# Depthwise convolution split over three engines, and layer 1 memory keys as three-pass products

## The edit

Convolution: tiles 0, 2, 4, 6 and 7 stay on VectorE, their running sums in PSUM until the last tap, which writes to SBUF. Tiles 1, 3 and 5 are made as ScalarE products of a row block and a tap's weight, two taps to a step, 16 steps a tile, in two buffers, and GpSimd adds them up, 128x512 at a time. ScalarE makes these steps at fixed places in its program: 27 beside pw1, 5 behind it, 16 beside memk0. Keys: memk1 becomes a split stage; its operand and its weights are split ahead of it on ScalarE and VectorE, whose order of work changes for that. The mean's sum moves to memk1 chunk 0, k-tile 1, the sum of squares to chunk 1, k-tile 5.

```diff
@@ -49,7 +49,7 @@
 BUCKETS = 32
 
 MEMORY = ["memk0", "memv0", "memk1", "memv1"]
-NATIVE = ["pw1", "memk0", "memv0", "memk1"]
+NATIVE = ["pw1", "memk0", "memv0"]
 
 
 COLUMNS = [
@@ -178,7 +178,12 @@
 
 LN_TABLE = 3
 
-BESIDE_PW1 = [13, 12, 11, 11, 11, 2, 12, 0]
+BESIDE_PW1 = [13, 14, 11, 14, 11, 6, 12, 0]
+
+CONV_POOL = [1, 3, 5]
+CONV_STEPS = (TAPS + 1) // 2
+CONV_PRODUCTS = [0, 0, 5, 5, 4, 4, 4, 5]
+CONV_OWN = [kt for kt in range(KT) if kt not in CONV_POOL]
 
 LN_MEAN, LN_SQUARES = 3, 6
 
@@ -306,6 +311,8 @@
         mv0 = phased("mv0", [P, TT, D], 32)
         upad = phased("upad", [P, KT, PAD + T], 40)
         conv = phased("conv", [P, KT, T], 49)
+        conv_part = phased("conv_part", [P, 2, 2, T], 8)
+        conv_sum = phased("conv_sum", [P, 2, 2, T], 12)
         taps = phased("taps", [P, TAPS, KT], 57)
         mu = phased("mu", [P, T], 58)
         relrep = place("relrep", [BUCKETS + 1, 2, G_HEADS, P], F32R, at=hA_at + 8 * KB)
@@ -378,6 +385,11 @@
 
         def col(name, i=0, n=1):
             return cols[:, COL[name] + i:COL[name] + i + n]
+
+        def conv_acc(kt):
+
+            i = CONV_OWN.index(kt) % 4
+            return score[:, i // 2, i % 2, :]
 
         def open_acc(st, c):
 
@@ -541,15 +553,30 @@
                     if after:
                         after(c)
 
-            def split_values():
-
-                st = STAGE["memv1"]
+            def split_keys(name, inside={}):
+
+                st = STAGE[name]
                 for c in range(st.chunks):
                     weights_ready(st, c)
-                    pe.wait_ge(S("memory_kept"), 3 * (KT // 2) + c - 1)
+                    pe.wait_ge(S("memory_kept"), MEMORY.index(name) * (KT // 2) + c - 1)
                     for kt in range(KT):
+                        if (c, kt) in inside:
+                            inside[c, kt]()
                         if c == 0:
                             pe.wait_ge(S("mem_lo"), kt // 2 + 1)
+                        for j in range(2):
+                            w, lo_w = (wsplit[:, c, i, kt * T + j * P:kt * T + (j + 1) * P] for i in range(2))
+                            mm = whole_tile(acc[:, c % 2, j, 0:T], w, lo_w, hA[:, kt, :].rearrange("p (s t) -> p s t", s=2),
+                                            kt == 0, kt == KT - 1)
+                    mm.then_inc(S("chunk_done"), 1)
+
+            def split_values(name):
+
+                st = STAGE[name]
+                for c in range(st.chunks):
+                    weights_ready(st, c)
+                    pe.wait_ge(S("memory_kept"), MEMORY.index(name) * (KT // 2) + c - 1)
+                    for kt in range(KT):
                         w, lo_w = (wsplit[:, c, i, kt * T:(kt + 1) * T] for i in range(2))
                         for tt in range(TT):
                             dst = acc[:, c % 2, tt, 0:T]
@@ -953,10 +980,8 @@
 
             native("memk0", mem_h[0], {kt: (S("mem_h"), kt + 1) for kt in range(KT)}, after=relative_biases)
             native("memv0", mem_h[0])
-            native("memk1", mem_h[1], {kt: (S("mem_h"), KT + kt + 1) for kt in range(KT)},
-                   after=None,
-                   inside={(1, 5): ln_mean, (2, 6): lambda: ln_sum(LN_SQUARES)})
-            split_values()
+            split_keys("memk1", {(0, 1): ln_mean, (1, 5): lambda: ln_sum(LN_SQUARES)})
+            split_values("memv1")
             residual("pw2", hM, {2 * p: [(S("ln_lo"), p + 1)] for p in range(PAIRS)}, "memq0")
             memory_attention(0, hA, mq0, mk0, lambda kt, at, n: mv0[:, kt, at:at + n], prob0, probT0,
                              (S("memory_kept"), 2 * KT), hM)
@@ -1540,8 +1565,37 @@
                 elif c == 5:
                     memory_gain(0, range(KT))
 
+            conv_steps = [(i, kt, n) for i, kt in enumerate(CONV_POOL) for n in range(CONV_STEPS)]
+            made = [0]
+
+            def conv_products(count):
+
+                for i, kt, n in conv_steps[made[0]:made[0] + count]:
+                    if n == 0:
+                        wait("u_ready", kt + 1)
+                        if i >= 2:
+                            wait("conv_pool", i - 1)
+                        dest = conv_sum[:, i % 2, :, :]
+                    else:
+                        m = i * (CONV_STEPS - 1) + n - 1
+                        if m >= 2:
+                            wait("conv_used", m - 1)
+                        dest = conv_part[:, m % 2, :, :]
+                    for tap in range(2 * n, min(2 * n + 2, TAPS)):
+                        u, w = upad[:, kt, tap:tap + T], taps[:, tap, kt:kt + 1]
+                        if tap == 0:
+                            last = nc.scalar.activation(dest[:, 0, :], u, ACT.Identity, bias=col("dw_b", kt), scale=w)
+                        else:
+                            last = nc.scalar.activation(dest[:, tap % 2, :], u, ACT.Copy, scale=w)
+                    last.then_inc(S("conv_made"), 1)
+                made[0] += count
+
+            wait("pad_ready", 1)
             for c in range(KT):
                 glu(c)
+                if c == 2:
+                    wait("consts_loaded", 16 * 5)
+                conv_products(CONV_PRODUCTS[c])
             wait("consts_loaded", 16 * 5)
             for h in range(G_HEADS):
                 last = nc.scalar.activation(relrep[:, 0, h, :], relT[:, h:h + 1].to_broadcast([BUCKETS + 1, P]), ACT.Copy)
@@ -1551,6 +1605,8 @@
             nc.scalar.activation(ada_w[:].rearrange("p a d -> p (a d)"), cact[:], ACT.Sigmoid).then_inc(S("cond_sig"), 1)
             nc.scalar.activation(ident_bf[:], ident[:], ACT.Copy).then_inc(S("ident_bf"), 1)
 
+            conv_products(5)
+
             def copy_biases(c):
 
                 row = rel_rows[:, c, :]
@@ -1559,6 +1615,7 @@
                                      ACT.Copy, scale=float(P) ** 0.5).then_inc(S("rel_copied"), 1)
                 wait("rel_copied", c + 1)
                 act.dma_start(skew_dram[c], row).then_inc(S("skew_stored"), 16)
+                conv_products(4)
                 if c == 3:
                     memory_gain(1, range(KT))
 
@@ -1622,7 +1679,7 @@
                 nc.scalar.activation(rstd[:, 0:1], col("ln_eps"), ACT.Ln).then_inc(S("log_table"), 1)
 
             beside = {
-                (0, 0): lambda: (ln_table(), ln_squares(range(PAIRS)), value_hi(0)),
+                (0, 0): lambda: value_hi(0),
                 (0, 1): lambda: (ln_root(), value_hi(1)),
                 (0, 2): lambda: (ln_silu(0), ln_silu(1), ln_hi(0), value_hi(2)),
                 (0, 3): lambda: (ln_silu(2), ln_hi(1), value_hi(3)),
@@ -1632,11 +1689,23 @@
                 (1, 3): lambda: pw2_hi(3),
             }
             memory_out("memk0", lambda c: mk0[:, 2 * c:2 * c + 2, :], copy_biases)
-            memory_out("memv0", lambda c: mv0[:, :, c * T:(c + 1) * T])
-            wait("skew_stored", 16 * G_HEADS)
-            for p in range(PAIRS):
-                nc.scalar.activation(hA[:, 2 * p:2 * p + 2, 0:T], mem_h[1][:, 2 * p:2 * p + 2, :],
-                                     ACT.Copy).then_inc(S("mem_hi"), 1)
+
+            def memory_operand():
+                wait("skew_stored", 16 * G_HEADS)
+                for p in range(PAIRS):
+                    wait("mem_h", KT + 2 * p + 2)
+                    nc.scalar.activation(hA[:, 2 * p:2 * p + 2, 0:T], mem_h[1][:, 2 * p:2 * p + 2, :],
+                                         ACT.Copy).then_inc(S("mem_hi"), 1)
+
+            def key_hi(c):
+                if c == 0:
+                    memory_operand()
+                if c == 3:
+                    ln_table()
+                    ln_squares(range(PAIRS))
+                split_hi(STAGE["memk1"], c, c)
+
+            memory_out("memv0", lambda c: mv0[:, :, c * T:(c + 1) * T], key_hi)
             memory_out("memk1", spill_at(0), spill_out(0))
             memory_out("memv1", spill_at(1), spill_out(1))
             for i in range(2):
@@ -2239,7 +2308,7 @@
             def conv_taps(n, made):
 
                 for i in range(n):
-                    begun = [kt for kt in range(made) if taps_done[kt] < TAPS][:2]
+                    begun = [kt for kt in CONV_OWN if kt < made and taps_done[kt] < TAPS][:2]
                     if not begun:
                         return
                     kt = begun[i % len(begun)]
@@ -2248,11 +2317,14 @@
                     u = upad[:, kt, tap:tap + T]
                     if tap == 0:
                         wait("u_ready", kt + 1)
-                        ins = V.tensor_scalar(conv[:, kt, :], u, w, col("dw_b", kt), ALU.mult, ALU.add)
+                        if CONV_OWN.index(kt) >= 4:
+                            wait("conv_tile", CONV_OWN.index(kt) - 3)
+                        ins = V.tensor_scalar(conv_acc(kt), u, w, col("dw_b", kt), ALU.mult, ALU.add)
                     else:
 
                         wait("conv_step", latest[kt])
```

(35 more changed lines are left out.)

## The computation

```python
def conformer_conv(h, w_pw1, b_pw1, w_dw, b_dw, ln_g, ln_b, w_pw2, b_pw2):
    u = h @ w_pw1 + b_pw1
    a, gate = jnp.split(u, 2, axis=-1)
    u = a * jax.nn.sigmoid(gate)
    u = lax.conv_general_dilated(              # causal, 31 taps, each channel by itself
        u, w_dw[:, None, :].astype(u.dtype), window_strides=(1,),
        padding=[(CONV_WIDTH - 1, 0)], dimension_numbers=("NWC", "WIO", "NWC"),
        feature_group_count=D_MODEL) + b_dw
    u = jax.nn.silu(layernorm(u, ln_g, ln_b))
    return u @ w_pw2 + b_pw2
...
# memory_cross_attention of layer l, on mem_n = rmsnorm(mem, norm_memsrc_g[l])
k = (mem_n @ w_k).reshape(B, MEM_LEN, MEM_HEADS, MEM_HEAD_DIM)
v = (mem_n @ w_v).reshape(B, MEM_LEN, MEM_HEADS, MEM_HEAD_DIM)
```

## The kernel as it stood

| what | before |
|---|---|
| time, median of 3 runs | 1430.04 us (1430.02 to 1430.22) |
| profiled execution: its own time, its span | 1430.49 us, 1428.7 us |
| TensorE busy | 1404.2 us (98%) |
| VectorE busy | 1117.3 us (78%) |
| ScalarE busy | 691.6 us (48%) |
| GpSimd busy | 32.8 us |
| one conv tap on VectorE (L2255, 128x256), x240 | 99.1 us in all, 472 ns mean |
| a scaled copy on ScalarE (L1524, 128x256), x16 | 6.6 us in all, 497 ns mean |
| a float32 subtraction on VectorE (L2314, 128x512), x4 | 2.5 us in all, 682 ns mean |

### Profiler output for the unedited kernel

One profiled execution on the slowest core, in us unless ns is written; L12 is line 12 of the kernel. 1 busy time (PEld: TensorE's weight loads), 2 busy tenths in 40 slices (PEclk: granted clock), 3 DMA queues, 4 the chain that ended last, 5 costly groups with the idle time before them and its releaser, 6 DMA issues.

```text
span 1428.7 us, 21848 instructions
## 1 busy us (share of the span) xinstructions
PE 1404.2 (98%) x8553; PEld 1242.1 (87%) x8553; DVE 1117.3 (78%) x1668; ACT 691.6 (48%) x900; POOL 32.8 (2%) x21
## 2 busy tenths in 40 slices
PE   9999999999999999999999999999999999999997
PEld 7888998988889888888888988888988889888887
DVE  6999766798767887768887779997577678898664
ACT  2322844555434555545563355554454357556442
POOL 0000000000000000000000000000024100000000
PEclk9999999999999999999999999999999999999999
DMA  7453753355776456525558747757554436476451
GB/s 294 148 177 125 270 195 118 119 206 201 258 265 207 170 203 217 178 96 179 189 202 285 279 171 272 267 194 260 203 203 145 170 98 211 167 280 217 141 179 64
DMA packets 61014, 279.31 MB, mean 196 GB/s; under 512 B 6686, under 2 KB 8159, under 8 KB 36352
## 3 DMA queue, kind: packets, MB, share of 16 engines
q1 hardware_dynamic: 56968, 270.56, 53.8%
q10 hardware_dynamic: 3960, 7.58, 1.5%
HBM read 273.89 MB, written 4.19 MB: 195 GB/s over the span
## 4 chain that ended last, share of the span: by engine, by line
PE 78%; DVE 16%; DMA 3%; ACT 1%; issue 1%; SPq 0%; DVEq 0%; ACTq 0%
PE acc L513 36%; PE acc L515 19%; DVE conv L2255 7%; PE acc L575 3%; PE acc L577 3%; PE acc L576 3%; DMA ada_w<-in_ada 3%; DVE wsplit L1822 2%; PE acc L675 2%; DVE ada_w L2211 1%; PE acc L539 1%; PE stat L760 1%; PE acc L679 1%; PE stat L872 1%; PE score L1111 1%
## 5 line engine op out<-in xcount | busy, mean ns | idle before, releaser
L513 PE MATMUL acc<-hA,wsplit 128*128 128x512 f32 x1664 | 585.9, 394 | 4.2 <-DVE tsum L1836 1.5
L1233 ACT ACTIVATE wsplit<-raw 128x2048 fp32r<-128x2048 f32 (+3 forms) x214 | 381.4, 1783 | 190.9 <-PE acc L515 147.1
L1822 DVE TENSOR_TENSOR wsplit<-raw,wsplit 128x2048 fp32r<-128x2048 f32 (+3 forms) x214 | 455.6, 2132 | 19.3 <-ACT wsplit L1233 19.2
L515 PE MATMUL acc<-hA,wsplit 128*128 128x256 f32 x1664 | 468.9, 282 | 0.0
L513 PEld LDWEIGHTS acc<-hA,wsplit 128*128 128x128 f32 x1664 | 312.4, 188 | 74.2 <-issue 4.3
L515 PEld LDWEIGHTS acc<-hA,wsplit 128*128 128x128 f32 x1664 | 314.4, 189 | 0.4
L513 PE MATMUL acc<-hid,wsplit 128*128 128x512 f32 x648 | 224.9, 392 | 0.0
L515 PE MATMUL acc<-hid,wsplit 128*128 128x256 f32 x648 | 181.1, 280 | 0.0
L1243 ACT ACTIVATE lowp<-acc 128x512 f32<-128x512 f32 (+1 forms) x118 | 69.1, 585 | 200.1 <-PE acc L515 172.1
L513 PEld LDWEIGHTS acc<-hid,wsplit 128*128 128x128 f32 x648 | 121.6, 188 | 26.9
L515 PEld LDWEIGHTS acc<-hid,wsplit 128*128 128x128 f32 x648 | 121.7, 188 | 0.0
(11 more groups left out here) (337 smaller groups left out, 2042.3 us busy)
## 6 DMA issues: line engine op xcount, KB each, us to landing
raw<-in_gu SPq DMA_DIRECT2D x44, 1024.0 KB, 4.9
ada_w<-in_ada SPq DMA_DIRECT2D x144, 256.0 KB, 4.7
raw<-in_up SPq DMA_DIRECT2D x32, 1024.0 KB, 4.9
raw<-in_down SPq DMA_DIRECT2D x32, 1024.0 KB, 5.0
raw<-in_dn SPq DMA_DIRECT2D x32, 704.0 KB, 4.2
raw<-in_pw SPq DMA_DIRECT2D x11, 1024.0 KB, 8.8
raw<-in_memk SPq DMA_DIRECT2D x8, 1024.0 KB, 4.9
raw<-in_memv SPq DMA_DIRECT2D x8, 1024.0 KB, 5.3
```

The lines of the kernel that those rows point to most:

```text
L513: nc.tensor.matmul(dst.rearrange("p (s t) -> p s t", s=2), w, h, start=start, stop=False, skip_group_check=True)
L515: return nc.tensor.matmul(dst[:, 0:T], lo_w, h[:, 0, :], start=False, stop=stop, skip_group_check=True)
L1233: nc.scalar.activation(wsplit[:, slot, 0, 0:elems_of(n)], raw[:, slot, 0:elems_of(n)], ACT.Copy).then_inc(S("w_hi"), 1)
L1822: V.tensor_tensor(wsplit[:, slot, 1, 0:e], raw[:, slot, 0:e], wsplit[:, slot, 0, 0:e].bitcast(F32), ALU.subtract).then_inc(S("w_lo"), 1)
```

## Measured

The edit cost 1.2% of the run time.

The changed kernel takes 1447.86 us (median of 4 runs, 1447.69 to 1448.46) against 1430.13 us for the kernel before on the same chip: ratio 1.0123, 95% interval 1.0111 to 1.0135. It is 17.7 us slower. The profiled execution has a span of 1445.9 us, 17.2 us more than before.

The account below looks back on a forecast made before the run. TensorE was taken as the limit, with one hole waiting for VectorE's last convolution taps. A gain of 10.6 us less 6 us of new stalls and lower clock left 4.6 us: 1425.5 us, range 1418 to 1435 us.

Parts of the forecast that it names:

- ScalarE has room, at 3.5 busy of 20 us.: On ScalarE: it was taken to have room for the 93 convolution products, some 40 us.
- VectorE's taps at 0.4 us each: On VectorE: 93 of 248 tap instructions go, some 37 us at 0.4 us each, so VectorE is done well ahead.
- GpSimd at 1.6 to 2.3 us an addition, ending at 113 to 128 us, with a stall of 1 us ahead of the second layer's keys: Before memk1: 42 full and 6 half additions on GpSimd from some 35 us, with 1 us of stall taken.
- the 117 us that it allowed: Before memk1, near 124 us: folds and splits need about 7 us, so additions ending past 117 us mean a stall.
- Sum of squares: 3 us of wait and 2 us of clock: In memk1: sum needed about 8.6 us in, ready at some 11.5 us; 3 us stall, 2 us lower clock.
- The gain of 10.6 us: Around memk1: 2.4 us of wait, 1.8 us of slow records and 6.4 us of TensorE work could go.
- The split keys' 20.8 us: In memk1: 64 split products at a split stage's pace take 20.8 us, against 27.2 us native.
- The way to the other side: GpSimd at 2.1 us or more per addition, ScalarE delays pw1, memk1 12 us late: about 1437 us; slower, chance 0.22.

## Review

### Why the prediction was wrong

**Main cause.** The changed kernel took 1447.9 us against 1430.1 us because the work put on ScalarE, GpSimd and VectorE beside the first projection made TensorE reach the second layer's keys at 150.0 us and not at 123.4 us: 26.6 us late. Of these, 21.0 us are waits for VectorE and for what it gets from ScalarE: 12.4 us for the relative-bias operands, 5.2 us for chunks of the projection to be taken out of PSUM, 3.4 us for the memory's norm. Most of the rest is the lower clock behind the waits, as where the key chunk behind the longest one took 9.6 us and the next 7.1 us. The key stage itself then took 25.0 us and not 33.5 us, which gives 8.5 us back, and the end came 17.2 us late. Taken apart, with the keys left native the kernel took 1453.7 us, so the moved convolution costs 23.4 us against the kernel before and the split keys give back 5.8 us. With the convolution left on VectorE and the keys split it took 1443.1 us, for the keys then waited 19.8 us for the last tap and the splits behind it.

**"ScalarE has room, at 3.5 busy of 20 us."** This step failed, and it put the delay of the projection at nothing. Room on average isn't room in program order. The 27 steps of products that ScalarE makes beside the projection stand ahead of its gates, which finish the chunks, and of the bias operands that TensorE needs. With two buffers a step comes every 1.41 us, at GpSimd's pace, not at ScalarE's own 0.91 us. VectorE's instruction behind each gate shows the gates' delay, 1.1 us of waits before (first line) and 6.7 us after (groups by line and form):

```profile
L2273 DVE SCALAR_TENSOR_TENSOR upad<-tsum,cols,upad 128x256 f32<-128x256 f32 x8 | 3.8, 480 | 1.1 <-ACT upad L1529 1.1
```

```profile
L2345 DVE SCALAR_TENSOR_TENSOR upad<-tsum,cols,upad 128x256 f32<-128x256 f32 x8 | 5.2, 647 | 6.7 <-ACT upad L1554 6.7
```

The bias operands began at 92.8 us, not at 67.7 us, and TensorE waited 12.4 us for what follows from them. With these operands alone made ahead of the last five steps the kernel took 1442.6 us, 5.3 us less.

**VectorE's taps at 0.4 us each.** The forecast took this pace for all taps and didn't ask which tiles are open together. With tiles 1, 3 and 5 gone, VectorE has a single tile open nearly all the time until 81 us, and each tap waits for the one before: 0.52 us. With tiles 2, 4 and 6 given away in their place the kernel took 1442.3 us, 5.5 us less. The larger number of taps beside the projection, which the forecast passed over, cost 4.5 us (1443.4 us with the old list). That VectorE does less in all, 18.6 us, is true and bought nothing in this kernel: it was relieved behind 120 us and burdened in the projection.

**GpSimd at 1.6 to 2.3 us an addition, ending at 113 to 128 us, with a stall of 1 us ahead of the second layer's keys.** Price, end and place were all off. An addition took 1.29 us, and yet the last one ended at 130.3 us, for GpSimd stood idle some 30 us between its first and last, mostly until ScalarE's next step was made. The key stage didn't wait for it, but by luck: TensorE itself reached that stage only at 150.0 us. On time, at 123.4 us, and with the 7.0 us that the folds and splits took in the kernel with the convolution on VectorE, it would have waited some 14 us, an estimate from these figures. The forecast's own figures don't give 1 us either: with half additions at half price the middle figure ends at 123 us (128 us counts them as full), 6 us or more past the 117 us that it allowed. What GpSimd did cost lay in the projection: with its additions cut to 8 columns the kernel took 1440.5 us, 7.3 us less, and on top of the three changes to tiles, taps and bias operands 1426.8 us, 7.0 us less.

**Sum of squares: 3 us of wait and 2 us of clock.** The wait measured 0.2 us, and no slow stretch follows. The forecast had TensorE ask for the sum 8.6 us into the key stage and get it at 11.5 us. TensorE asked at 10.3 us, since its 26 products up to there take 0.35 us each and the mean's sum stands among them, and got it at 10.5 us. In the best version below, where TensorE is on time, the wait is 0.2 us as well.

**The gain of 10.6 us.** The direction was right, and one term was too large. The wait of 2.4 us and the slow records behind it are gone. The split keys' 20.8 us used the pace of a stage whose products leave two records each; a product of the split keys leaves three, 0.117 us apart, which makes 22.4 us. The whole stage gave 8.5 us. A version that keeps this and mends the rest, with two tiles on GpSimd from the fifth chunk on, took 1423.7 us, and with the bias operands earlier on both engines 1421.0 us, 9.4 us faster than the kernel before (ratio 0.9931, 0.9915 to 0.9948).

**The way to the other side** was named, that ScalarE waits for GpSimd and delays the projection, with the keys 12 us late, 1437 us and a chance of 0.22. The mechanism was the right one in part, for the wrong reason (an addition of 2.1 us or more, where 1.29 us was enough) and too small, for the keys began 26.6 us late. It left out VectorE's chains and taps, which together with the early operands account for 14.1 us (1433.8 us with the three changed).

### What to carry to other kernels

An engine with much idle time can still be the one that delays, if new work is put ahead of something short that others wait for: go through its program in order, give each new piece the pace of its slowest partner (here two buffers and a consumer at 1.41 us), and count when the next old instruction begins. When tiles are shared out, look at what stays: a set of dependent chains needs at least two open at every moment. And the work was unloaded with profit when it began late, nearer to its deadline, and not where it first became possible; here that came together with fewer tiles and earlier operands, and wasn't tried alone.

### What the runs showed of the hardware

- GpSimd's float32 addition of 128x512 took 1.29 us, one every 1.41 us with a wait on the one before. The Trainium skill, "GPSIMD Engine Reference", section 3.1, gives about 2.6 cycles an element at 1.2 GHz for such an addition, from which an estimate for 512 elements is 1.1 us. The trace agrees on the price of an element: the additions of 128x256 took 0.73 us, so 256 elements more cost 0.56 us, 2.6 cycles each at that clock, and some 0.17 us are fixed. VectorE's own of that size took 0.68 us.
- Beside GpSimd, VectorE's additions with two SBUF inputs took 1.75 and 1.57 us, not 0.68, and 0.69 us again once GpSimd's additions were cut short; its taps, with one input in SBUF and the sum in PSUM, stayed at 0.48 us. The Trainium skill, "GPSIMD Engine Reference", section 1, has GpSimd and VectorE share the SBUF interfaces and names VectorE instructions in a 2-port mode or with two SBUF inputs as those that contend. By that rule the trace agrees, the additions slowed and the taps not. So the sums in PSUM should have kept the taps clear of GpSimd, but no run put them back into SBUF beside it.
- A VectorE chain whose every instruction waits for the one before ran at 0.52 us an instruction, two interleaved chains at 0.40 us.
- Behind a wait of 12.4 us TensorE ran at a granted clock of 0.50 (1.2 GHz) with 6 records in 2 us, from 102 us on at 1.00 (2.4 GHz) with 11.
